# Slots opened at the merge and the first expert's places counted from a spread copy of its affinities, in a two-block fp32 layer stack with expert-choice routing

## What was changed

Slots 16 and 17 open at the stage merge instead of routed, and 20 and 21 at routed instead of out. To make that possible the raw transposed state `HTf` moves to two other places (pages 114 and 122) and `WK` shares the page of `AF`. A new constant `ties` (256 KB, loaded once in each layer by GpSimd's queue after the merge) holds, for each pair of tokens, 1 or the next fp32 below 1. TensorE spreads the affinities to the first expert over 128 partitions (two transposes into bank 2), and two SCALAR_TENSOR_TENSOR instructions of VectorE compare and sum them, which gives each token's place in the first expert by count. The gather of expert 0 then goes by these places. The four rounds for all 16 experts run after that, beside the gather and the first products of expert 0; the transpose back (`turn_chosen`) and the triangular product (`count_places`) stand between expert 0's products on TensorE. The `warm` count ahead of the first gather is 6 instead of 3.

```diff
--- before.py
+++ after.py
@@ -307,11 +307,11 @@
         used(first[f"gate{l}", 0] + 4, first[f"bra{l}", 0])
         events.extend(("open", i, ("stage", f"att{l}", "PE", "DVE", "ACT")) for i in (8, 12, 13, 22, 23))
         used(first[f"bra{l}", 0], first[f"wo{l}", 0])
-        events.extend(("open", i, ("stage", f"merge{l}", "PE", "DVE")) for i in (14, 15))
+        events.extend(("open", i, ("stage", f"merge{l}", "PE", "DVE")) for i in (14, 15, 16, 17))
         used(first[f"wo{l}", 0], N1 + (l + 1) * NL)
         events.extend(("open", i, ("stage", f"last{l}", "PE")) for i in (18, 19))
-        events.extend(("open", i, ("stage", f"out{l}", "PE")) for i in (20, 21, 24))
-        events.extend(("open", i, ("stage", f"routed{l}", "PE")) for i in (16, 17))
+        events.append(("open", 24, ("stage", f"out{l}", "PE")))
+        events.extend(("open", i, ("stage", f"routed{l}", "PE")) for i in (20, 21))
         for e_ in range(16):
             for kind in ("eg", "eu", "ed"):
                 for i in [0, 1]:
@@ -340,6 +340,7 @@
     s_x, s_s0, s_pv = [sig("d_x0"), sig("d_x1")], sig("d_slab_half"), sig("d_params")
     s_id, s_m, s_c = sig("d_ident"), sig("d_mask"), sig("d_small")
     s_wf, s_rg, s_b, s_l = sig("d_wf"), sig("d_rg"), sig("d_relative"), sig("d_sel")
+    s_ties = sig("d_ties")
     s_fg, s_rt, s_io, s_nf, s_o = sig("d_final"), sig("d_router"), sig("d_iota"), sig("d_normf"), sig("d_out")
     s_bt = [sig(f"d_bias{i}") for i in range(4)]
     stages = {}
@@ -433,15 +434,16 @@
     PTL = [row("ptl0", 138, 1024), row("ptl1", 142, 1024)]
     ML, MLraw, TMPL = Two("ml", 114, 122, 8), mat("mlraw", 122, 8), [mat("tmpl0", 112, 2), mat("tmpl1", 162, 2)]
     btiles = [row(f"bias{i}", 146 + 2 * i, 512) for i in range(4)]
-    HTf = mat("htf", 189, 8)
+    HTf = [mat(f"htf{h}", p_, 4)[:, c, :] for h, p_ in enumerate((114, 122)) for c in range(4)]
     XE = mat("xe", 198, 8, 32)
     PO, PG = (mat(f"pick{k}", 113, 8, 32)[:, 4 * k:4 * k + 4, :] for k in range(2))
     TP, GZ = row("tp", 197, 256), row("gz", 112, 256)
     LG = par("fw", 0, 32)
     L2 = LG.rearrange("p (b n) -> p b n", b=2)
-    AF, WK = (mat(f"af{i}", p_, 1)[:, 0, :] for i, p_ in enumerate((164, 197)))
+    AF, WK = (mat(f"af{i}", p_, 1)[:, 0, :] for i, p_ in enumerate((164, 164)))
     TRI, MT = at("tri", 128, 5632)[:, :], c_tmp[:, 0:32]
     TA = row("ta", 199, 256)
+    TIES, ABOVE = mat("ties", 199, 2), mat("above", 162, 2)
     YE, HA = row("ye", 200, 256), row("ha", 164, 256)
 
     rot = {}
@@ -1049,7 +1051,7 @@
                     for c in range(4, 8):
                         raw_turn(l, c)
                 P.wait_ge(*(dve_s if k % 2 else act_s)["ht", l, k])
-                t = e.matmul(bk[4][32 * j:32 * j + 32, 0:256], RW[:, k, :], HTf[:, k, :], start=(k < 4), stop=(k >= 4))
+                t = e.matmul(bk[4][32 * j:32 * j + 32, 0:256], RW[:, k, :], HTf[k], start=(k < 4), stop=(k >= 4))
             t.then_inc(*pe_s.mark(("router", l)))
             reached(f"routed{l}", "PE")
             reader[4] = [(dve_s, ("af", l))]
@@ -1060,31 +1062,41 @@
                 t = e.matmul(bk[7][:, tb * 16:(tb + 1) * 16], AF[:, tb * 128:(tb + 1) * 128], ID4, start=True, stop=True)
             t.then_inc(*pe_s.mark(("logit", l)))
             reader[7] = [(act_s, ("aff", l))]
-            keep([(dve_s, ("rs", f"e{l}", 1)), (dve_s, ("lmax", l)), (act_s, ("aff", l))], 3, 0)
+            keep([(dve_s, ("rs", f"e{l}", 1)), (dve_s, ("lmax", l))], 3, 0)
+            keep([(act_s, ("aff", l))], 1, 0)
             P.wait_ge(*dve_s["aff", l])
+            bank_free(2)
+            for tb in range(2):
+                t = e.transpose(bk[2][:, tb * 128:tb * 128 + 128], L2[:, tb, 0:1].to_broadcast([128, 128]), ident[:, :])
+            t.then_inc(*pe_s.mark(("spread", l)))
+            reader[2] = [(dve_s, ("first", l))]
             bank_free(5)
             for tb in range(2):
                 t = e.matmul(bk[5][0:16, 0:256].rearrange("p (m a) -> p a m", a=4)[:, 2 * tb:2 * tb + 2, :], L2[:, tb, :],
                              ident[:, :].rearrange("p (a m) -> p a m", a=2), start=True, stop=True, skip_group_check=True)
             t.then_inc(*pe_s.mark(("afft", l)))
             reader[5] = [(dve_s, ("out", l, 0))]
-            keep([(dve_s, ("top", l, r)) for r in range(3)], 4, 0)
-            P.wait_ge(*dve_s["top", l, "all"])
-            bank_free(6)
-            for a in range(4):
-                t = e.matmul(bk[6][64 * (a % 2):64 * (a % 2) + 64, a // 2 * 16:a // 2 * 16 + 16],
-                             WK[0:16, :].rearrange("p (m a) -> p a m", a=4)[:, a, :], ident[0:16, 0:16], start=True, stop=True)
-            t.then_inc(*pe_s.mark(("turned", l)))
-            reader[6] = [(dve_s, ("mask", l))]
-            P.wait_ge(*s_io["tri"])
-            warm(4, 1)
-            P.wait_ge(*dve_s["mask", l])
-            bank_free(5)
-            e.matmul(bk[5][:, 0:16], TRI, MT[:, 0:16], start=True, stop=True)
-            e.matmul(bk[5][:, 16:32], TRI, MT[:, 16:32], start=True, stop=False)
-            t = e.matmul(bk[5][:, 16:32], TRI[:, 127:128].to_broadcast([128, 128]), MT[:, 0:16], start=False, stop=True)
-            t.then_inc(*pe_s.mark(("rank", l)))
-            reader[5] = [(dve_s, ("rank", l))]
+
+            def turn_chosen():
+
+                P.wait_ge(*dve_s["top", l, "all"])
+                bank_free(6)
+                for a in range(4):
+                    t = e.matmul(bk[6][64 * (a % 2):64 * (a % 2) + 64, a // 2 * 16:a // 2 * 16 + 16],
+                                 WK[0:16, :].rearrange("p (m a) -> p a m", a=4)[:, a, :], ident[0:16, 0:16], start=True, stop=True)
+                t.then_inc(*pe_s.mark(("turned", l)))
+                reader[6] = [(dve_s, ("mask", l))]
+
+            def count_places():
+
+                P.wait_ge(*s_io["tri"])
+                P.wait_ge(*dve_s["mask", l])
+                bank_free(5)
+                e.matmul(bk[5][:, 0:16], TRI, MT[:, 0:16], start=True, stop=True)
+                e.matmul(bk[5][:, 16:32], TRI, MT[:, 16:32], start=True, stop=False)
+                t = e.matmul(bk[5][:, 16:32], TRI[:, 127:128].to_broadcast([128, 128]), MT[:, 0:16], start=False, stop=True)
+                t.then_inc(*pe_s.mark(("rank", l)))
+                reader[5] = [(dve_s, ("rank", l))]
 
             def pick_tokens(ex):
 
@@ -1130,7 +1142,7 @@
                 t.then_inc(*pe_s.mark(("gt", l, ex)))
 
             back_order = [(0, 0), (0, 2), (1, 1), (1, 3), (0, 1), (0, 3), (1, 0), (1, 2)]
-            warm(4, 3)
+            warm(4, 6)
             pick_tokens(0)
             warm(4, 2)
             turn_tokens(0)
@@ -1138,7 +1150,11 @@
             for ex in range(16):
                 expert_up(ex, "eg", 0)
                 reader[0] = [(dve_s, ("ea", l, ex))]
+                if ex == 0:
+                    turn_chosen()
                 gates(ex)
+                if ex == 0:
+                    count_places()
                 expert_up(ex, "eu", 1)
                 reader[1] = [(dve_s, ("eh", l, ex))]
                 if ex < 15:
...
 
         def small_sums():
@@ -1776,36 +1792,41 @@
             V.wait_ge(*dve_s.now)
             rc = c_rc[:, 0:2].rearrange("p (b a) -> p b a", a=1).to_broadcast([128, 2, 16])
             e.tensor_tensor(L2, L2, rc, ALU.mult).then_inc(*dve_s.mark(("aff", l)))
+            V.wait_ge(*s_ties["ties", l])
+            V.wait_ge(*pe_s["spread", l])
+            V.wait_ge(*dve_s["aff", l])
+            for tb in range(2):
+                t = e.scalar_tensor_tensor(ABOVE[:, tb, :], TIES[:, tb, :], L2[:, tb, 0:1], bk[2][:, 0:256], ALU.mult, ALU.is_lt,
+                                           accum_out=c_mx[:, tb:tb + 1])
+            t.then_inc(*dve_s.mark(("first", l)))
             wk = WK[0:16, :]
-            V.wait_ge(*pe_s["afft", l])
-            src = bk[5][0:16, 0:256]
-            for r in range(4):
-                V.wait_ge(*dve_s.now)
-                e.max(c_tmp[0:16, 8 * r:8 * r + 8], src).then_inc(*dve_s.mark(("top", l, r)))
-                V.wait_ge(*dve_s.now)
-                e.match_replace(wk, c_tmp[0:16, 8 * r:8 * r + 8], src,
+            src = [bk[5][0:16, 0:256], wk, wk, wk]
+
+            def top(r):
+                V.wait_ge(*pe_s["afft", l])
+                V.wait_ge(*dve_s["out", l, r - 1] if r else dve_s["first", l])
+                e.max(c_tmp[0:16, 8 * r:8 * r + 8], src[r]).then_inc(*dve_s.mark(("top", l, r)))
+
+            def take_out(r):
+                V.wait_ge(*dve_s["top", l, r])
+                e.match_replace(wk, c_tmp[0:16, 8 * r:8 * r + 8], src[r],
                                 -1.0).then_inc(*dve_s.mark(("top", l, "all") if r == 3 else ("out", l, r)))
-                src = wk
-            V.wait_ge(*pe_s["turned", l])
-            e.tensor_scalar(MT, bk[6][:, 0:32], 0.0, None, ALU.is_lt).then_inc(*dve_s.mark(("mask", l)))
-            V.wait_ge(*pe_s["rank", l])
-            V.wait_ge(*dve_s["mask", l])
```

(37 more changed lines are left out.)

## The computation

```python
def expert_choice_ffn(h, w_router, w_gate, w_up, w_down):
    B, S, D = h.shape                        # 1, 256, 1024
    cap = CAPACITY_FACTOR * S // N_EXPERTS   # 32 tokens for each of 16 experts
    aff = jax.nn.softmax(jnp.einsum('bsd,de->bse', h, w_router).astype(jnp.float32), axis=-1)
    gate, idx = lax.top_k(jnp.swapaxes(aff, 1, 2), cap)
    bidx = jnp.arange(B)[:, None, None]
    xe = h[bidx, idx]
    a = jnp.einsum('becd,edf->becf', xe, w_gate)
    u = jnp.einsum('becd,edf->becf', xe, w_up)
    ye = jnp.einsum('becf,efd->becd', jax.nn.silu(a) * u, w_down)
    return jnp.zeros_like(h).at[bidx, idx].add(gate[..., None].astype(h.dtype) * ye)

    for l in range(DEPTH_2):                 # 2 layers
        h = h + hybrid_mixer(rmsnorm_2(h, norm_mix[l]), w_in[l], w_branch_a[l], w_branch_b[l],
                             b_gate[l], sink_logit[l], w_out[l])
        h = h + expert_choice_ffn(rmsnorm_2(h, norm_ffn[l]), w_router[l], w_expert_gate[l],
                                  w_expert_up[l], w_expert_down[l])
```

## The kernel as it stood

| | |
|---|---|
| median of 3 runs | 1827.84 us (1826.77 to 1829.47) |
| span of the profiled execution | 1825.9 us |
| PE, PEld busy | 1550.8 us (85%), 1193.0 us (65%) |
| DVE, ACT, POOL busy | 760.8 us (42%), 596.5 us (33%), 75.0 us (4%) |
| DMA | 566.93 MB, mean 311 GB/s |
| chain that ended last | PE 60%, DMA 33%, DVE 3% |

### One profiled run, no edit

One profiled execution on the slowest core, in us unless ns is written; L12 is line 12 of the kernel. 1 busy time (PEld: TensorE's weight loads), 2 busy tenths in 40 slices (PEclk: granted clock), 3 DMA queues, 4 the chain that ended last, 5 costly groups with the idle time before them and its releaser, 6 DMA issues.

```text
span 1825.9 us, 34141 instructions
## 1 busy us (share of the span) xinstructions
PE 1550.8 (85%) x15344; PEld 1193.0 (65%) x15344; DVE 760.8 (42%) x1566; ACT 596.5 (33%) x1063; POOL 75.0 (4%) x85
## 2 busy tenths in 40 slices
PE   8999999999999999976676666999999966566665
PEld 8989998998899898632333333899996533233232
DVE  7886578887555665210110110546663111011011
ACT  5765546665555653000000000546642000000001
POOL 1020000000110001000000000001010000000000
PEclk9999999999999999988878878999999988887888
DMA  6544446544463568999999999844488999999997
GB/s 262 185 142 162 162 178 237 196 180 168 167 272 128 197 263 358 410 429 430 430 429 431 429 430 429 358 163 158 181 352 363 428 431 430 429 430 430 429 430 307
DMA packets 45682, 566.93 MB, mean 311 GB/s; under 512 B 6640, under 2 KB 7184, under 8 KB 10336
## 3 DMA queue, kind: packets, MB, share of 16 engines
q1 hardware_dynamic: 40176, 552.62, 74.0%
q0 software_dynamic: 3584, 11.51, 1.8%
q10 hardware_dynamic: 1776, 0.62, 0.1%
HBM read 563.66 MB, written 1.05 MB: 309 GB/s over the span
## 4 chain that ended last, share of the span: by engine, by line
PE 60%; DMA 33%; DVE 3%; another core or an unknown queue 2%; ACT 1%; issue 0%; DVEq 0%; ACTq 0%; SPq 0%
DMA slab<-in_slabs 32%; PE bank L585 14%; PE bank L586 14%; PE bank L587 14%; PE bank L1118 6%; PE bank L1166 3%; PE bank L1184 1%; PE bank L942 1%; PE bank L1001 1%; PE bank L1095 1%; PE bank L965 1%; DMA sm<-in_fb 1%; DVE wl L1206 1%; DVE xc L1329 0%
## 5 line engine op out<-in xcount | busy, mean ns | idle before, releaser
L1118 PE MATMUL bank<-slab,xe 128*32 128x256 f32 x4096 | 306.9, 455 | 151.8 <-DMA slab<-in_slabs 151.7
L1206 DVE TENSOR_TENSOR wl<-slab,wh 128x1024 fp32r<-128x1024 f32 (+1 forms) x286 | 348.2, 1231 | 186.3 <-ACT wh L1863 186.0
L585 PE MATMUL bank<-hth,wh 128*128 128x256 f32 x1344 | 387.1, 288 | 0.1
L586 PE MATMUL bank<-htl,wh 128*128 128x256 f32 x1344 | 380.0, 283 | 0.0
L587 PE MATMUL bank<-hth,wl 128*128 128x256 f32 x1344 | 379.9, 283 | 0.0
L1863 ACT ACTIVATE wh<-slab 128x1024 fp32r<-128x1024 f32 (+1 forms) x286 | 296.3, 1046 | 168.8 <-PE bank L587 157.9
L1118 PEld LDWEIGHTS bank<-slab,xe 128*32 128x32 f32 x4096 | 142.5, 126 | 298.3 <-DMA slab<-in_slabs 191.6
L585 PEld LDWEIGHTS bank<-hth,wh 128*128 128x128 f32 x1344 | 257.3, 191 | 9.8 <-issue 7.8
L586 PEld LDWEIGHTS bank<-htl,wh 128*128 128x128 f32 x1344 | 257.5, 192 | 0.1
L587 PEld LDWEIGHTS bank<-hth,wl 128*128 128x128 f32 x1344 | 257.3, 191 | 0.0
L1166 PE MATMUL bank<-slab,ha 128*32 128x256 f32 x2048 | 148.2, 440 | 80.7 <-DMA slab<-in_slabs 78.4
(11 more groups left out here) (383 smaller groups left out, 2193.9 us busy)
## 6 DMA issues: line engine op xcount, KB each, us to landing
slab<-in_slabs SPq DMA_DIRECT2D x251, 2048.0 KB, 47.8
slab<-in_slabs SPq DMA_DIRECT2D x23, 1024.0 KB, 11.3
bias<-in_bias POOLq DMA_DIRECT2D x32, 192.0 KB, 3.3
bias<-in_bias POOLq DMA_DIRECT2D x8, 256.0 KB, 6.5
x<-in_x SPq DMA_DIRECT2D x2, 512.0 KB, 4.4
rg<-in_rg POOLq DMA_DIRECT2D x1, 1024.0 KB, 10.4
bt<-in_rel POOLq DMA_DIRECT2D x1, 768.0 KB, 14.0
fg<-in_final_g POOLq DMA_DIRECT2D x1, 512.0 KB, 3.9
```

The lines of the kernel that those rows point to most:

```text
L585: e.matmul(o, wh, xh, start=start, stop=False, skip_group_check=True)
L586: e.matmul(o, wh, xl, start=False, stop=False, skip_group_check=True)
L1118: t = e.matmul(bk[bank][32 * j:32 * j + 32, 0:256], XE[:, c, :], w[:, k, 256 * j:256 * j + 256], start=(c == 0), stop=(c == 7))
L1206: e.tensor_tensor(lo, src, hi.bitcast(F32), ALU.subtract).then_inc(*dve_l.mark(p))
```

## Measured

Faster: a run takes 0.53% less time than it did.

| | |
|---|---|
| after, median of 5 runs | 1816.82 us (1815.21 to 1824.18) |
| before, median of the runs beside it | 1827.94 us (1826.77 to 1831.49, 5 runs) |
| ratio, 95% interval | 0.9947 [0.9936, 0.9958] |
| profiled execution after | 1824.18 us, span 1822.4 us |

The change makes the kernel faster by 0.53%, about 9.7 us (7.7 to 11.7 by the interval; 0.0053 x 1828). The profiled execution is the longest of the five; a part of the reason is told with the third experiment.

What follows compares the result with a forecast made beforehand. The prediction took DMA at 430 GB/s to bound the experts' stretches. Per layer, 4.8 us of hole less 0.5 us of added work made 4.3 us, 8.6 us for two layers, so 1819.2 us, 80% between 1815.5 and 1823.8.

Steps and rivals of the forecast that it cites:

- the experts are bound by the DMA: Experts' stretches: DMA busy throughout at 430 GB/s, TensorE 70 of 100 us; only DMA idle time removed ahead shortens a layer.
- the pair of slots opened at the merge: Output projection: 2 MB, 4.9 us of transfer, fills the 4.8 us hole; alone it moves the shortage to before expert 0.
- expert 0 starts about 4.8 us sooner: Transposed affinities to first pick: 6.5 us becomes about 0.5 for the spread plus 1.1 for two comparisons; slots free as much sooner.
- the small shortage behind the start of expert 0: First layer at 731 to 734, where the DMA moves 342 GB/s: claimed to stay.
- the ties (256 KB, 0.6 us of transfer) and the products between expert 0's: Added work per layer: 0.6 us transfer and about 1.3 us TensorE, mostly behind the DMA limit; together counted 0.5 us.
- The strongest other side: Ties land late behind the slab queue, or rounds hold TensorE and slot freeing: 1829 us; no chance of its own given.

Runs made afterwards that it cites:

- the third experiment: The unaltered kernel of the change run again on the same chip as its two halves, against the kernel before: 1816.97 us, ratio 0.9947 [0.9935, 0.996].
- the second trace of the change: Profile of the unaltered kernel of the change when run again beside its two halves; span 1815.3 us, the runs' median 1816.97 us.

## Afterwards

### Why the prediction was right

The prediction said 1819.2 us, between 1815.5 and 1823.8; the median is 1816.8 us, and the ratio of 0.9947 [0.9936, 0.9958] stands for a gain of 9.7 us where 8.6 was forecast.

The main cause of the outcome, as runs show it: the experts' stretches are bound by the DMA (428 to 430 GB/s in their slices), so a layer gets shorter only by DMA time that is won ahead of them, and the two parts of the change win it together. Before, the DMA lost 6.8 and 7.1 us against 430 GB/s in the 42 us around the routers of the two layers: 4.8 us in a hole in the output projection, where it moved as little as 38 GB/s for want of a free slot, and some 2 us behind the start of expert 0. With the slots opened earlier and nothing else, the time didn't move (ratio 1.0001 [0.9992, 1.001]): the hole closed and one of 6.5 us stood at the start of expert 0. With the count of the first expert's places and the slots of before, the gain was 4.0 us (ratio 0.9978 [0.9968, 0.9988]): expert 0 started 5.1 us sooner, but the hole stayed at 4.7 us, and only the 2 us per layer behind the old start went. Both together cut the loss to 2.1 and 2.2 us, 9.7 us less for the two layers, which is the 0.53% gained and more than twice the sum of the halves.

Point by point:

- That the experts are bound by the DMA: right. After the change the DMA still moves 428 to 430 GB/s in the slices of the experts, and TensorE is busy 5 to 7 tenths of them. The Trainium skill, page "DMA: Bandwidth & Descriptors", section "Where 436 GB/s comes from", puts the ceiling of a core's 16 ports at 435 GB/s, and the trace agrees to about 1%. The same section says that for transfers between HBM and SBUF the HBM side binds, at about 358 GB/s a core (the 716 GB/s of a stack divided by its two cores); with this program on one core the trace held 430 from HBM, and the measurement decides.
- That the pair of slots opened at the merge fills a hole of 4.8 us but alone only moves it: right. With only the slots opened earlier the DMA moved 437 and 421 GB/s where it had moved 38, and 12 GB/s in the 3 us around the start of expert 0.
- That expert 0 starts about 4.8 us sooner (the prediction's own terms, 6.5 - 0.5 - 1.1, make 4.9): right, and 0.3 us too small. From the copy of the router's output to its first product it took 13.0 us before and 7.8 after, so it starts 5.1 us sooner. Spreading the affinities took 0.37 us for the two transposes (0.5 forecast), the two comparisons 0.9 (1.1 forecast). SyncE's longest wait for expert 0's products fell from 13.7 to 8.6 us, so the slots come free as much sooner, as forecast.
- That the small shortage behind the start of expert 0 stays: right in size. Of the 6.8 and 7.1 us lost around the routers 2.1 and 2.2 are left in both traces of the change, about what is left when the hole of 4.8 is taken off. Its place differs: in the first trace it stands behind the router's copy, in the second about half of it stands ahead.
- That the ties (256 KB, 0.6 us of transfer) and the products between expert 0's cost 0.5 us per layer: not shown. The forecast was 4.8 - 0.5 = 4.3 us per layer, and the loss fell by 4.7 and 4.9 us. The ties start at 694.3 in the second trace of the change, and 693 to 699 moved 249 and 345 GB/s, against 169 and 306 before, so the stretch had room for them. The products take 0.58 + 0.76 = 1.34 us of TensorE (1.3 forecast), and TensorE is busy throughout there while the DMA moves only 343 and 341 GB/s (734 to 740 in the first trace), so nothing shows that they hide behind the DMA. Against the kernel with only the slots opened earlier the loss fell by 4.6 us per layer where expert 0 started 5.1 us sooner, which leaves room for some 0.5 us; no run leaves the products out. The forecast fell 1.1 us short by the ratio, which is inside the interval; the earlier start, 0.3 us per layer larger than forecast, is some 0.6 of it.
- The strongest other side, that the ties land late or the rounds hold TensorE, at 1829 us: did not happen. The comparison's only wait was 0.59 us for the spread of the affinities, with the ties issued some 28 us ahead of it, and the transpose back and the triangular product followed the products before them on TensorE without a gap (735.22, 735.80 and 736.37, each where the one before ended).

### What to carry to other kernels

Where a stream of loads is the bound and runs through a fixed number of slots, ask of each hole in the DMA both what opened a slot too late and what will free the next one. In these runs an earlier first use won back only loss that stood behind it, and earlier slots only moved loss there. Here 4.9 us of earlier transfer and a 5.1 us earlier start gained 0.53% together, and 0.0% and 0.22% alone; so add up the loss over the whole stretch before and behind the first use, and see which part each half of a change can reach. To make a first use come sooner, give the first consumer a cheap way of its own to its input, and do the full work for the others beside its products.

### What the runs showed of the hardware that was not expected

- A load of eight numbers in the first microseconds of the program, beside slabs of 2 MB, was issued at 12.0 to 12.5 us in each of five traces, but the engine behind it could go on only at 23.5 to 28.9 us, after a wait of 1.7 to 7.1 us, and everything up to the first router moved with it: less the wait, the copy of the router's output lies at 716.6 to 716.8 us in all five.
